# One weight chunk in four of the up-projections gets its low part from an accumulating DMA instead of VectorE

## The chip, the core and the metric

One core of a Trainium2 chip runs the kernel. The metric is the device time of one execution in microseconds. What is compared is the median of several runs.

## What is computed

One encoder layer on a residual stream `h` of 256 tokens by 2048 features, all in float32. The reference, cut to what matters here:

```python
f1 = swiglu_ffn(rms_norm(h, ffn1_pre_g), ffn1_w_in, ffn1_w_out)
h = h + 0.5 * rms_norm(f1, ffn1_post_g)
mix = hybrid_mixer(rms_norm(h, mix_pre_g), w_in, b_gate, sink_a, rpb_b, w_up_a, w_up_b, w_out)
h = h + rms_norm(mix, mix_post_g)
f2 = swiglu_ffn(rms_norm(h, ffn2_pre_g), ffn2_w_in, ffn2_w_out)
h = h + 0.5 * rms_norm(f2, ffn2_post_g)

# in hybrid_mixer, with attention outputs A and B of 256 x 1024 each
ya = A @ w_up_a            # 1024 x 2048: the up-projections
yb = B @ w_up_b            # 1024 x 2048
m = sigmoid(ga + bga) * ya + sigmoid(gb + bgb) * yb
return m @ w_out
```

The up-projections `w_up_a` and `w_up_b` are the only part that the change touches.

## The kernel before

**Split products.** TensorE multiplies float32r operands, so each float32 operand x is split into a rounded high part and a low part x - high. A product is the sum of three matmuls: high by high, high by low, and low by high (lines 1184 to 1186). Activations are split once. Weights are split as they come from HBM.

**Chunks.** A weight chunk is 128 rows by 512 columns (256 KB). All projections of the layer form one sequence of 1456 chunks, numbered by `c`. The up-projections are chunks `C_UP` to `C_UP + 63`: four column blocks `u`, in each 8 chunks of `w_up_a` and then 8 of `w_up_b`. For one chunk TensorE does six matmuls of 512 columns (two token tiles, three products), in `chunk()`.

**The path of a chunk, and its rings.**

1. SyncE (SP) loads two chunks at once, a piece of 512 KB, into `raw`, which has `RAW = 4` piece slots (line 349). A piece may be loaded when `lo_ready` counts the low parts of the piece four before it as formed (line 347). SP issues in program order, so what stands behind a waiting load waits too: later loads, and the store and fetch of turned blocks (lines 311 and 318).
2. ScalarE (ACT) writes the high part into `WH`, a ring of `WS = 8` chunks (line 555). It waits for the landing of the piece and, by `chunk_done`, for TensorE to be done with chunk c - 8.
3. VectorE (DVE) writes the low part, `raw - WH`, into `WL`, a ring of 8 (line 799), and counts it in `lo_ready`.
4. TensorE (PE) waits for `lo_ready` (line 1190) and multiplies.

So a piece slot turns over once in eight chunks, and ACT runs at most eight chunks ahead of TensorE.

**Other work around the up-projections.** ACT computes the sigmoids of the gates (line 731). DVE combines the two sides (`mix_a`, `mix_b`, lines 1083 to 1097) and turns the sum with 32x32 transposes into `Zmix` (line 855). SP stores that and fetches it back into `Ymix`, and ACT and DVE split it (lines 611 and 862). GpSimd (POOL) issues the loads of the gates' bias, two of 256 KB for each gate block (line 531); it has no other work from there until the mixer's norm. The order of all this is written out by hand in the loops of each engine.

Of the kernel before, what the change touches and what calls it, by code (L numbers as in the profile page):

```python
# [28 lines left out]
F32 = mybir.dt.float32  # L29
F32R = mybir.dt.float32r  # L30
ALU = mybir.AluOpType
ACT = mybir.ActivationFunctionType
AX = mybir.AxisListType

P = 128
# [18 lines left out]
RAW = 4  # L54
# [18 lines left out]
C_UP = C_GATE + GATE_BLOCKS * DC  # L73
C_WOUT = C_UP + OUT_BLOCKS * 2 * A_Q
# [59 lines left out]
def slots_of(c):  # L134

    return 2 * WS if any(n - WS <= c < n + 2 * WS for n in (C_QKV, C_F2IN)) else WS
# [4 lines left out]
    return norm + norm // 2 + 1 + (t if norm % 2 else 0)  # L141


def unit_tile(u):

    if u < 2 * SKEW:
        return u % SKEW, range(u // SKEW, u // SKEW + 1)
    return u - SKEW, range(TT)


def layer_kernel(nc, x, ffn1_pre_g, ffn1_w_in, ffn1_w_out, ffn1_post_g, mix_pre_g, w_in, b_gate,
# [4 lines left out]
    with ctx:  # L156
# [3 lines left out]
        def place(name, shape, dt, offset=None):  # L160
            size = int(np.prod(shape[1:])) * 4
            if offset is None:
                size = -(-size // 32) * 32
                offset = at[0]
                at[0] += size
            return nc.alloc_sbuf_tensor_at(name, shape, dt, offset=offset), offset

        h, _ = place("h", [P, TT, D], F32)
        XH, _ = place("XH", [P, DC, SEQ], F32R)
# [17 lines left out]
        psum_, _ = place("psum_", [P, 16, TT], F32)  # L187
        esink, _ = place("esink", [P, 16, TT], F32)
        rinv, _ = place("rinv", [P, 16, TT], F32)

        fg, _ = place("fg", [P, TT, D], F32, o_yl)
        gp_ffn, _ = place("gp_ffn", [P, D], F32, o_xl)
# [38 lines left out]
        def weight_hi(c):  # L231
            return (EH if in_second_ring(c) else WH)[:, c % WS, :]

        def weight_lo(c):
            return (EL if in_second_ring(c) else WL)[:, c % WS, :]
# [21 lines left out]
        def sem(name):  # L257
            return ctx.enter_context(nc.semaphore(name))
# [33 lines left out]
        probs_turned, probs_stored, probs_landed, y_done, y_hi, y_lo = map(  # L292
            sem, ["probs_turned", "probs_stored", "probs_landed", "y_done", "y_hi", "y_lo"])
        sig_ready = sem("sig_ready")
        dve_step = sem("dve_step")
        stored = sem("stored")

# [9 lines left out]
        def _(sp):  # L307
# [29 lines left out]
            def load(chunk, weights, first, chunks, block, more=0, units=None, di=0, at=0, z=Z, y=Y, gap=4):  # L337

                for k in range(0, chunks, 2):
                    if units is not None and k == at:  # L340
                        store_blocks(z, units, di)
                    if units is not None and k == at + gap:
                        fetch_blocks(y, units, di)
                    piece = (chunk + k) // 2
                    if piece >= RAW:

                        sp.wait_ge(lo_ready, 2 * (piece - RAW) + 2 + more)
                    src = weights[bass.ds(block, 1), first + k:first + k + 2, :, :].rearrange("b c p n -> p (b c) n")
                    sp.dma_start(raw[:, piece % RAW, :, :], src).then_inc(raw_landed[piece % RAW], 16)

# [116 lines left out]
        @block.gpsimd  # L467
        def _(pool):
            pool.memset(ident[:, :], 0.0).then_inc(ident_ready, 1)
            pool.wait_ge(ident_ready, 1)  # L470
            pool.affine_select(out=ident[:, :], in_=ident[:, :], compare_op=ALU.not_equal, fill=1.0, base=0,  # L471
                               pattern=[[-1, P]], channel_multiplier=1).then_inc(ident_ready, 1)

            def inverse_root(n):

                pool.wait_ge(consts_ready, 1)
                pool.wait_ge(ms_ready, roots_through(n))
                pool.tensor_tensor(rstd[:, n, :], ms[:, n, :], neghalf[:, :], ALU.pow).then_inc(rstd_ready, 1)

            def inverse_root_of(n, t):  # L480

                pool.wait_ge(ms_ready, roots_through(n, t))
                pool.tensor_tensor(rstd[:, n, t:t + 1], ms[:, n, t:t + 1], neghalf[:, t:t + 1], ALU.pow).then_inc(rstd_ready, 1)

            inverse_root(0)

            pool.wait_ge(xt_lo, DC)
            pool.memset(rpad[:, :], 0.0).then_inc(pad_zeroed, 1)
            pool.wait_ge(pad_zeroed, 1)
            for hd in range(B_H):  # L490
                pool.dma_start(rpad[hd * RPB_USED:(hd + 1) * RPB_USED, GRID_W - 16:GRID_W - 16 + RPB_C],
                               rpb_b[0, hd, 8 - ROWS:7 + ROWS, :]).then_inc(pad_landed, 16)
            pool.wait_ge(pad_landed, 16 * B_H)
            pool.dma_start(sink[:, :], sink_a.broadcast_to([P, A_Q])).then_inc(sink_landed, 16)

            for hd in range(B_H):

                pool.wait_ge(chunk_done, RPB_FIRST + hd * RPB_EVERY)
                rows = slice(hd * RPB_USED, (hd + 1) * RPB_USED)
                pool.dma_start(rscr[:].rearrange("(a c b) -> a c b", c=GRID_W, b=PADW)[rows],  # L500
                               rpad[rows, :].unsqueeze(1).broadcast_to([RPB_USED, GRID_W, PADW])).then_inc(pad_stored, 16)
            pool.wait_ge(pad_stored, 16 * B_H)

            pool.wait_ge(chunk_done, C_F1OUT)
            pool.dma_start(gp_ffn[:, :], ffn1_post_g.broadcast_to([P, D])).then_inc(post_gain_landed, 16)

            for t in range(TT):
                inverse_root_of(1, t)
            pool.wait_ge(chunk_done, C_QKV)
            pool.dma_start(distA[:, :, :], alibi_dist.rearrange("(t p) k -> p t k", p=P)).then_inc(masks_landed, 16)  # L510
            pool.dma_start(maskB[:, :, :], natten_mask.rearrange("(t p) k -> p t k", p=P)).then_inc(masks_landed, 16)
            inverse_root(2)

            for hd in range(B_H):
                for r in range(ROWS):

                    pool.wait_ge(chunk_done, C_QKV + hd * DC + 12 + 4 * r)
                    half = slice((r % 2) * GRID_W, (r % 2 + 1) * GRID_W)
                    first = (hd * RPB_USED + ROWS - 1 - r) * GRID_W * PADW + GRID_W - 1
                    src = bass.AP(rscr, first, [[PADW - 1, GRID_W], [GRID_W * PADW, ROWS], [1, GRID_W]])  # L520
                    dst = biasB[half, hd, r // 2, :].rearrange("p (a b) -> p a b", a=ROWS)
                    pool.dma_start(dst, src).then_inc(rpb_landed[hd], 16)

            for b in range(GATE_BLOCKS):

                pool.wait_ge(chunk_done, C_GATE + b * DC + 2)
                if b:
                    pool.wait_ge(gate_bias_landed, 16 * TT * b)
                cols = slice(b * NB, (b + 1) * NB)
                for t in range(TT):  # L530
                    pool.dma_start(gates[:, t, cols], b_gate[:, cols].broadcast_to([P, NB])).then_inc(gate_bias_landed, 16)

            pool.wait_ge(m_ready, TT * OUT_BLOCKS)
            pool.dma_start(gp_mix[:, :], mix_post_g.broadcast_to([P, D])).then_inc(post_gain_landed, 16)
            for t in range(TT):
                inverse_root_of(3, t)
            inverse_root(4)

            pool.wait_ge(chunk_done, C_F2OUT)
            pool.dma_start(gp_ffn[:, :], ffn2_post_g.broadcast_to([P, D])).then_inc(post_gain_landed, 16)  # L540
            for t in range(TT):
                inverse_root_of(5, t)
# [3 lines left out]
        def _(act):  # L546
            def split_hi(c, more=0):

                if c in (0, 2):
                    act.wait_ge(even_landed[c // 2], 16)  # L550
                elif c % 2 == 0 or c in (1, 3):
                    act.wait_ge(raw_landed[c // 2 % RAW], 16 * (c // 2 // RAW + 1) + more * (16 // (2 * RAW)))
                if c >= WS:
                    act.wait_ge(chunk_done, c - slots_of(c) + 1 + more)
                act.activation(weight_hi(c), raw[:, c // 2 % RAW, c % 2, :], ACT.Copy).then_inc(hi_ready, 1)  # L555

            def first_hi(c):
# [229 lines left out]
        def _(dve):  # L787
# [8 lines left out]
            def split_lo(c, more=0):  # L796

                dve.wait_ge(hi_ready, c + 1 + more)
                dve.tensor_tensor(weight_lo(c), raw[:, c // 2 % RAW, c % 2, :],  # L799
                                  weight_hi(c).bitcast(F32), ALU.subtract).then_inc(lo_ready, 1)  # L800

# [378 lines left out]
        def _(pe):  # L1180
# [7 lines left out]
            def chunk(c, b, hi, lo, first, last, more=0):  # L1188

                pe.wait_ge(lo_ready, c + 1 + more)  # L1190
                for t in range(TT):
                    mm = half(c, b, t, hi, lo, first, last)
                mm.then_inc(chunk_done, 1)
# [221 lines left out]
```

## Time and profile before

| | us |
|---|---|
| time, median of 3 runs | 2028.57 (2027.86 to 2028.58) |
| span of the profiled execution, first to last instruction | 2026.0 |
| TensorE busy in that span | 2017.0 |
| VectorE busy | 1236.9 |
| ScalarE busy | 1041.3 |
| GpSimd busy | 50.0 |

No time of its own is listed for the profiled execution beside its span. The span is 2.57 us under the median of the runs, and what lies before the first and behind the last instruction is in that difference. An engine's busy time is a sum over the whole execution. What a stage costs is read from the rows of that stage.

### The profile page before, as it was taken

What the parts mean: (1) busy time and instruction counts of PE and PEld (TensorE: products, weight loads), DVE (VectorE), ACT (ScalarE), POOL (GpSimd) and SP (SyncE); (2) the same over time, 40 slices, a digit from 0 to 9 for tenths busy, and PEclk for the clock granted to TensorE, in tenths of its full rate; (3) what the DMA queues carried; (4) which work ended last, traced back from release to release, by engine and by line L of the source; (5) the groups of instructions that cost most, each with busy time, mean ns of one, the idle gap of its engine ahead of it and who ended that gap; (6) DMA issues with size and microseconds to landing.
All of it is one profiled execution on the core that took longest, in us unless ns stands there. A gap on an engine that the chain in (4) does not pass through costs nothing.

```text
span 2026.0 us, 26524 instructions
## 1 busy us (share of the span) xinstructions
PE 2017.0 (100%) x8914; PEld 1671.0 (82%) x8914; DVE 1236.9 (61%) x1967; ACT 1041.3 (51%) x1829; POOL 50.0 (2%) x86
## 2 busy tenths in 40 slices
PE   9999999999999999999999999999999999999998
PEld 8888888888888888888888888888888888888886
DVE  6655555655555576667777676765556565555554
ACT  7445544555444564445444555655555555544443
POOL 1000000000000011110000000000000000000000
PEclk9999999999999999999999999999999999999999
DMA  8887777777666679987777787586777776776664
GB/s 299 236 231 223 214 220 222 222 221 250 195 191 196 194 225 268 257 250 213 230 230 229 220 248 232 187 257 211 215 215 211 232 215 214 217 231 195 195 190 145
DMA packets 262222, 448.07 MB, mean 221 GB/s; under 512 B 17656, under 2 KB 59896, under 8 KB 261760
## 3 DMA queue, kind: packets, MB, share of 16 engines
q1 hardware_dynamic: 257520, 435.09, 70.7%
q0 software_dynamic: 4336, 11.82, 2.9%
q8 instruction: 45, 0.74, 0.2%
q14 instruction: 33, 0.27, 0.0%
q10 hardware_dynamic: 288, 0.16, 0.0%
HBM read 419.47 MB, written 27.51 MB: 221 GB/s over the span
## 4 chain that ended last, share of the span: by engine, by line
PE 100%; DVE 0%; DVEq 0%; ACT 0%; issue 0%; POOL 0%; ACTq 0%; POOLq 0%
PE acc L1184 33%; PE acc L1186 33%; PE acc L1185 33%; PE tp L1308 1%; PE tp L1321 1%; PE tp L1331 0%; PE tp L1222 0%; DVE h L899 0%; PE acc L1231 0%; DVE fg L872 0%; DVEq L156 0%; ACT tmp L629 0%; PE acc L1237 0%; PE acc L1234 0%; POOL ident L471 0%
## 5 line engine op out<-in xcount | busy, mean ns | idle before, releaser
L799 DVE TENSOR_TENSOR WL<-raw,WH 128x512 fp32r<-128x512 f32 x1424 | 967.5, 690 | 756.7 <-ACT WH L555 754.7
L555 ACT ACTIVATE WH<-raw 128x512 fp32r<-128x512 f32 x1424 | 888.1, 630 | 932.7 <-PE acc L1186 830.7
L1184 PE MATMUL acc<-WH,XH 128*128 128x512 f32 x2030 | 793.9, 391 | 0.0
L1186 PE MATMUL acc<-WH,XL 128*128 128x512 f32 x2030 | 789.9, 389 | 0.0
L1185 PE MATMUL acc<-WL,XH 128*128 128x512 f32 x2030 | 789.9, 389 | 0.0
L1186 PEld LDWEIGHTS acc<-WH,XL 128*128 128x128 f32 x2030 | 381.1, 188 | 79.3
L1184 PEld LDWEIGHTS acc<-WH,XH 128*128 128x128 f32 x2030 | 381.2, 188 | 79.1 <-issue 0.5
L1185 PEld LDWEIGHTS acc<-WL,XH 128*128 128x128 f32 x2030 | 381.2, 188 | 78.5
L1184 PE MATMUL acc<-WH,MH 128*128 128x512 f32 x688 | 267.6, 389 | 0.0
L1185 PE MATMUL acc<-WL,MH 128*128 128x512 f32 x688 | 267.6, 389 | 0.0
L1186 PE MATMUL acc<-WH,ML 128*128 128x512 f32 x688 | 267.6, 389 | 0.0
L1184 PEld LDWEIGHTS acc<-WH,MH 128*128 128x128 f32 x688 | 129.2, 188 | 26.9
L1186 PEld LDWEIGHTS acc<-WH,ML 128*128 128x128 f32 x688 | 129.2, 188 | 26.8
L1185 PEld LDWEIGHTS acc<-WL,MH 128*128 128x128 f32 x688 | 129.2, 188 | 26.6
L1184 PE MATMUL acc<-WH,YH 128*128 128x512 f32 x128 | 50.0, 390 | 0.0
L1185 PE MATMUL acc<-WL,YH 128*128 128x512 f32 x128 | 49.8, 389 | 0.0
L1186 PE MATMUL acc<-WH,YL 128*128 128x512 f32 x128 | 49.8, 389 | 0.0
L855 DVE STREAM_TRANSPOSE Z<-tmp 128x512 f32<-128x512 f32 x58 | 37.9, 690 | 1.0
L846 DVE SCALAR_TENSOR_TENSOR tmp<-acc,rstd,tmp 128x512 f32<-128x512 f32 x44 | 30.9, 744 | 0.0
L862 DVE TENSOR_TENSOR ML<-Y,MH 128x512 f32 (+1 forms) x44 | 28.4, 688 | 0.0
L1185 PEld LDWEIGHTS acc<-WL,YH 128*128 128x128 f32 x128 | 24.0, 188 | 5.0
L1184 PEld LDWEIGHTS acc<-WH,YH 128*128 128x128 f32 x128 | 24.0, 188 | 5.0
(110 smaller groups left out, 647.6 us busy)
## 6 DMA issues: line engine op xcount, KB each, us to landing
raw<-in_ffn_w_in SPq DMA_DIRECT2D x350, 512.0 KB, 3.8
raw<-in_ffn_w_out SPq DMA_DIRECT2D x176, 512.0 KB, 3.6
raw<-in_w_in SPq DMA_DIRECT2D x136, 512.0 KB, 5.0
turned_blocks<-Z SPq DMA_DIRECT2D x33, 512.0 KB, 3.1
Y<-turned_blocks SPq DMA_DIRECT2D x132, 128.0 KB, 4.6
raw<-in_w_out SPq DMA_DIRECT2D x32, 512.0 KB, 4.2
raw<-in_w_up_a SPq DMA_DIRECT2D x16, 512.0 KB, 5.1
raw<-in_w_up_b SPq DMA_DIRECT2D x16, 512.0 KB, 4.6
```

Of the source, the lines that this page charges most:

```text
L555: act.activation(weight_hi(c), raw[:, c // 2 % RAW, c % 2, :], ACT.Copy).then_inc(hi_ready, 1)
L799: dve.tensor_tensor(weight_lo(c), raw[:, c // 2 % RAW, c % 2, :], weight_hi(c).bitcast(F32), ALU.subtract).then_inc(lo_ready, 1)
L846: dve.scalar_tensor_tensor(out=tmp[:, t, :], in0=acc[:, 2 * (b % 2) + t, :], scalar=rstd[:, norm, t:t + 1], in1=tmp[:, t, :], op0=ALU.mult ...
L855: dve.transpose(z[:, t, :].rearrange("p (j a s) -> p a j s", j=4, a=4), tmp[:, t, :].rearrange("p (a j s) -> p a j s", a=4, j=4)).then_inc ...
L862: dve.tensor_tensor(lo[:, bass.ds(first, 4), t * P:(t + 1) * P].rearrange("p a (i s) -> p a i s", i=4), y[:, t, :].rearrange("p (i a s) -> ...
L1184: pe.matmul(a, hi[:, tok], weight_hi(c), start=first, stop=False)
L1185: pe.matmul(a, hi[:, tok], weight_lo(c), start=False, stop=False)
L1186: return pe.matmul(a, lo[:, tok], weight_hi(c), start=False, stop=last)
L1308: mm = pe.matmul(tp[:, bank, t * SEQ:(t + 1) * SEQ], QT[:, qi, t * P:(t + 1) * P], QT[:, ki, :], start=True, stop=True)
L1321: mm = pe.matmul(y_bank(n), V[:, kt, v0:v0 + HD], prob_turned(n, kt), start=kt == 0, stop=kt == TT - 1)
```

## The change

Of the 64 chunks of the up-projections, the 16 with `c % 4 == 3` (`added(c)`; each is the second half of every other piece) get their low part in another way. ACT writes the negated rounded chunk into `WL`, before it writes the high part into `WH`. POOL then issues a DMA of 256 KB that adds the chunk in `raw` onto `WL` (`accum_op=ALU.add`), so that `WL` holds `raw - high`. DVE writes one column of a small tile in place of the subtraction, and counts `lo_ready` with it. TensorE waits for the DMA's landing (`low_added`, two semaphores in turn) before it multiplies with such a chunk. So does SP before it loads the piece that goes into the same slot of `raw`, and POOL before it issues the second DMA after it.

```diff
+def added(c):
+
+    return C_UP <= c < C_WOUT and c % 4 == 3
+
+
+def adds_before(c):
+
+    return sum(added(k) for k in range(C_UP, c))
...
+        counted, _ = place("counted", [P, 16], F32)
...
                         sp.wait_ge(lo_ready, 2 * (piece - RAW) + 2 + more)
+                        if added(2 * (piece - RAW) + 1):
+                            n = adds_before(2 * (piece - RAW) + 1)
+                            sp.wait_ge(low_added[n % 2], 16 * (n // 2 + 1))
...
+            for k in range(adds_before(C_WOUT)):
+                c = C_UP + 4 * k + 3
+                pool.wait_ge(negated, k + 1)
+                if k >= 2:
+                    pool.wait_ge(low_added[k % 2], 16 * (k // 2))
+                pool.dma_start(weight_lo(c), raw[:, c // 2 % RAW, 1, :], accum_op=ALU.add).then_inc(low_added[k % 2], 16)
...
+                if added(c):
+                    act.activation(weight_lo(c), raw[:, c // 2 % RAW, c % 2, :], ACT.Copy, scale=-1.0).then_inc(negated, 1)
                 act.activation(weight_hi(c), raw[:, c // 2 % RAW, c % 2, :], ACT.Copy).then_inc(hi_ready, 1)
...
                 dve.wait_ge(hi_ready, c + 1 + more)
+                if added(c):
+                    dve.memset(counted[:, adds_before(c):adds_before(c) + 1], 0.0).then_inc(lo_ready, 1)
+                    return
...
                 pe.wait_ge(lo_ready, c + 1 + more)
+                if added(c):
+                    k = adds_before(c)
+                    pe.wait_ge(low_added[k % 2], 16 * (k // 2 + 1))
```

On ACT, at the start of the up-projections, the high parts before the change stand one to a chunk, and every second one waits for a piece (`raw_landed`):

```order
L555 ACTIVATE WH<-raw 128x512 [waits chunk_done,raw_landed0]
L555 ACTIVATE WH<-raw 128x512 [waits chunk_done]
L555 ACTIVATE WH<-raw 128x512 [waits chunk_done,raw_landed1]
L555 ACTIVATE WH<-raw 128x512 [waits chunk_done]
L555 ACTIVATE WH<-raw 128x512 [waits chunk_done,raw_landed2]
```

In the changed kernel the same stretch of ACT reads as follows (L580 is the high part, L579 the negated copy).

```order
L580 ACTIVATE WH<-raw 128x512 [waits chunk_done,raw_landed0]
L580 ACTIVATE WH<-raw 128x512 [waits chunk_done]
L580 ACTIVATE WH<-raw 128x512 [waits chunk_done,raw_landed1]
L579 ACTIVATE WL<-raw 128x512 [waits chunk_done]
L580 ACTIVATE WH<-raw 128x512
L580 ACTIVATE WH<-raw 128x512 [waits chunk_done,raw_landed2]
```

One activation more stands ahead of the high part of every fourth chunk, and it is what releases POOL.

On SP, in the first two column blocks, the loads before the change wait only for `lo_ready`:

```order
L349 DMA raw<-in_w_up_b 128x2x512 [waits lo_ready] x3
L349 DMA raw<-in_w_up_a 128x2x512 [waits lo_ready] x4
L349 DMA raw<-in_w_up_b 128x2x512 [waits lo_ready] x4
L311 DMA turned_blocks<-Zmix 128x2x512 [waits blocks_turned]
L349 DMA raw<-in_w_up_a 128x2x512 [waits lo_ready] x2
```

In the changed kernel the same stretch of SP begins so.

```order
L365 DMA raw<-in_w_up_b 128x2x512 [waits low_added0,lo_ready]
L365 DMA raw<-in_w_up_b 128x2x512 [waits lo_ready]
L365 DMA raw<-in_w_up_b 128x2x512 [waits low_added1,lo_ready]
L365 DMA raw<-in_w_up_a 128x2x512 [waits lo_ready]
L365 DMA raw<-in_w_up_a 128x2x512 [waits low_added0,lo_ready]
```

Every second load now also waits for an accumulating DMA, and the load behind it stands behind that wait.

On POOL, behind the last loads of the gates' bias, the 16 new DMAs stand in a row:

```order
L547 DMA gates<-in_b_gate 128x512 [waits gate_bias_landed,chunk_done]
L547 DMA gates<-in_b_gate 128x512
L554 DMA WL<-raw 128x512 [waits negated] x2
L554 DMA WL<-raw 128x512 [waits low_added0,negated]
L554 DMA WL<-raw 128x512 [waits low_added1,negated]
```

Nothing that POOL did before moves; the new DMAs fill the stretch in which it waited for the mixer's norm.

## Rows read from the trace of the kernel before

**Rows 1.** The page: busy time of each engine, share of the span, instructions

```profile
PE 2017.0 (100%) x8914; PEld 1671.0 (82%) x8914; DVE 1236.9 (61%) x1967; ACT 1041.3 (51%) x1829; POOL 50.0 (2%) x86
```

**Rows 2.** Busy time by stretch, gates' end, up-projections: clock, DMA share, GB/s last

```profile
1100.00:1122.00 22.00, 22.00 (x99) 18.29 (x98) 16.77 (x34) 11.95 (x26) 1.06 (x2) 1.00 0.75 233
1122.00:1143.00 21.00, 21.00 (x95) 17.46 (x94) 12.73 (x21) 12.65 (x21) 0.00 (x0) 1.00 0.62 200
1143.00:1165.00 22.00, 22.00 (x99) 18.22 (x98) 15.23 (x24) 11.55 (x20) 0.00 (x0) 1.00 0.80 215
1165.00:1187.00 22.00, 22.00 (x99) 18.22 (x98) 16.48 (x26) 12.49 (x22) 0.00 (x0) 1.00 0.85 255
1187.00:1211.00 24.00, 24.00 (x108) 19.87 (x107) 18.11 (x30) 15.08 (x27) 0.00 (x0) 1.00 0.80 244
```

**Rows 3.** All waits from 1165 to 1187: total us, times, longest us

```profile
DVE WL L799 <- ACT WH L555: 5.9, 7, 1.7
ACT WH L555 <- DMA raw<-in_w_up_a: 5.1, 3, 2.2
ACT WH L555 <- PE acc L1186: 4.6, 8, 0.8
```

**Rows 4.** Groups of instructions in 1120 to 1212: busy us, mean ns, idle before

```profile
L799 DVE TENSOR_TENSOR WL<-raw,WH 128x512 fp32r<-128x512 f32 x66 | 43.4, 687 | 27.0 <-ACT WH L555 26.7
L555 ACT ACTIVATE WH<-raw 128x512 fp32r<-128x512 f32 x67 | 40.8, 628 | 38.3 <-PE acc L1186 25.5 <-DMA raw<-in_w_up_a 8.6 <-DMA raw<-in_w_out 4.2
```

**Rows 5.** Timeline of SP: start, duration, issues of loads merged

```profile
1123.97 0.37 SPq L349 DMA_DIRECT2D raw<-in_w_up_b  x1
...
1139.31 8.53 SPq L349 DMA_DIRECT2D raw<-in_w_up_b  x4
```

**Rows 6.** Timelines of ACT and DVE: start, duration, idle before and releaser

```profile
1122.58 0.63 ACT L555 ACTIVATE WH<-raw 128x512 fp32r<-128x512 f32 x1 [0.67 <-PE acc L1186]
...
1200.48 0.63 ACT L555 ACTIVATE WH<-raw 128x512 fp32r<-128x512 f32 x1 [0.67 <-PE acc L1186]
1202.71 1.15 ACT L555 ACTIVATE WH<-raw 128x512 fp32r<-128x512 f32 x2 [1.59 <-DMA raw<-in_w_out]
...
1123.25 0.69 DVE L799 TENSOR_TENSOR WL<-raw,WH 128x512 fp32r<-128x512 f32 x1 [0.61 <-ACT WH L555]
```

**Rows 7.** TensorE's matmuls of the up-projections: ns min/median/max, first and last start

```profile
L1184 PE MATMUL acc<-WH,YH x128: 389/389/580, 1122.4 to 1210.5; 128*128 128x512 f32 x128
```

**Rows 8.** Loads of weights issued from 1120 to 1212: KB, median us to landing

```profile
raw<-in_w_up_b SPq DMA_DIRECT2D x14, 512.0 KB, 4.1
raw<-in_w_up_a SPq DMA_DIRECT2D x12, 512.0 KB, 5.9
```

**Rows 9.** The gates' bias loads (line 531): durations on POOL, and landing

```profile
L531 POOL DMA_DIRECT2D gates<-in_b_gate x16: 537/537/566, 927.1 to 1102.6; - x16
...
DMA to landing us min/median/max: 3.8/4.9/6.3
```

**Rows 10.** DMA issues of the whole execution: count, KB each, median us to landing

```profile
turned_blocks<-Z SPq DMA_DIRECT2D x33, 512.0 KB, 3.1
...
out_h<-h SPq DMA_DIRECT2D x8, 256.0 KB, 2.4
...
rpb_padded<-rpad POOLq DMA_DIRECT2D x8, 222.2 KB, 8.9
...
distA<-in_alibi_dist POOLq DMA_DIRECT2D x1, 256.0 KB, 3.3
maskB<-in_natten_mask POOLq DMA_DIRECT2D x1, 256.0 KB, 3.5
```

**Rows 11.** The queue of SP's DMAs: packets, MB, share of 16 engines' span

```profile
q1 hardware_dynamic: 257520, 435.09, 70.7%
```

More of the change, by code:

```diff
@@ L294, in layer_kernel @@
         sig_ready = sem("sig_ready")
+        negated, low_added = sem("negated"), [sem("low_added0"), sem("low_added1")]
         dve_step = sem("dve_step")
```

## The prediction

> **What bounds the kernel now.** I read the busy times first. TensorE is busy for 2017.0 of 2026.0 us [rows 1], so an edit can shorten the run only where TensorE waits. Then the stretches: in the up-projections, from 1122 to 1211 us, TensorE is busy for the whole of each stretch at full clock [rows 2]. The waits say the same: ACT waits for TensorE and for late pieces, DVE waits for ACT, and TensorE stands in no row [rows 3]. DVE, which the change relieves, is busy for 62.55 of 89 us there (12.73 + 15.23 + 16.48 + 18.11) [rows 2] and spends 27.0 us waiting for ACT [rows 4]. Nothing is to be gained on this path; the question is what the new path of every fourth chunk delays.
>
> Two clocks of the ring decide that. **The period:** four loads of SP take 8.53 us from the start of the first to the end of the last, which lasts 0.37, so they start every 2.72 us [rows 5]. A chunk takes TensorE 1.36 us, and a slot of `raw` has to turn over in 8 x 1.36 = 10.88 us. **The lead:** ACT starts the last chunk of the up-projections at 1200.48; the next row already waits for the first piece of the output projection [rows 6]. TensorE's last high-by-high matmul there starts at 1210.5 [rows 7] and is the fourth of its chunk's six, 0.68 us after the chunk's start, which is 1209.8. So from ACT's start a chunk has 9.3 us until TensorE needs it.
>
> Before the change both clocks have room. ACT starts a chunk at 1122.58, DVE ends its low part at 1123.25 + 0.69 = 1123.94 [rows 6], and SP issues the load into the freed slot at 1123.97 [rows 5], 1.39 us after ACT's start. The loads of the up-projections land after 4.1 us (`w_up_b`) and 5.9 us (`w_up_a`) [rows 8]. ACT wants the first of the new chunks seven chunks later, at 9.52 us: 1.39 + 5.9 = 7.3 fits on the median. ACT has waited up to 2.2 us for a late piece all the same [rows 3], which the lead of 9.3 us swallows.
>
> **The change part by part.**
>
> DVE loses 16 subtractions of 0.69 us (11 us) and gains 16 writes of one column. This is worth nothing, because it lies beside TensorE's work and DVE waits there anyway. ACT gains 16 activations of 0.63 us, 10 us in 89; it idles for 38.3 us there [rows 4], so its total is no bound, but in each chunk concerned the 0.63 us counts in the sums below. POOL issues 16 DMAs. Its DMA of the same size took it 0.54 us [rows 9], and it has 5.44 us between two. It did nothing in these four stretches [rows 2], and nothing that it did before is queued behind the new waits until the mixer's norm.
>
> The cost is the round trip of a slot of `raw`. In it stand, one behind the other: the negated copy 0.63, the accumulating DMA from issue to landing (A), SP's load from issue to landing (L), the high part of the piece's first chunk 0.63, and again the negated copy. The hand-offs were 0.03 to 0.04 us each [rows 5, 6], 0.1 together. The turn takes 1.36 + A + L and must fit in 10.88.
>
> A is not in the trace; no DMA there accumulates. The nearest rows are POOL's DMAs of 256 KB: 3.3 and 3.5 us for the masks [rows 10], 3.8 to 6.3 with a median of 4.9 for the gates' bias [rows 9], whose last pair ran in a stretch as crowded as these (a DMA share of 0.75, here 0.62 to 0.85) [rows 2]. An accumulation also has to read its destination. 256 KB more cost a store from SBUF 3.1 - 2.4 = 0.7 us [rows 10]. So A is at least 3.3, and I take 4.9 + 0.7 = 5.6; at most I take 8.9, what POOL's slowest DMA of about this size took (222 KB in 8.9) [rows 10].
>
> L is 4.1 to 5.9, and half of the 16 waiting loads are of each kind, so 5.0. The accumulations use the same engines. 435.09 MB of SP's queue took 70.7% of 2026 us [rows 11], that is 0.86 us for 256 KB on all 16. If half of that falls in the way of a load, L is 5.4.
>
> With these, a turn takes 1.36 + 5.6 + 5.4 = 12.36 us, 1.48 more than 10.88. Chunks 3, 11, ..., 59 share one slot, 7, 15, ..., 63 the other. Both chains run side by side, in order on SP and ACT, so they lose the same time together and not twice. Eight uses make seven turns: 7 x 1.48 = 10.4 us of delay for ACT. The first of it is covered by the lead: 9.3 - 0.63 - 0.1 - 5.6 = 3.0 us. **TensorE waits for 10.4 - 3.0 = 7.4 us** in sum, from about the third turn on. Behind the last added chunk the output projection's chunks go the old way and ACT catches up, but time that TensorE has lost does not return.
>
> One published rule speaks against this sum. The trace's row is the gates' bias, 4.9 us for 256 KB [rows 9]. The Trainium skill, "DMA: Bandwidth & Descriptors", section "Anatomy of one DMA", gives a GpSimd DMA as about 2.0 us plus its bytes at 436 GB/s: an estimate of 2.6 us. By that rule a turn would take about 9.4 us and TensorE would wait for nothing. The trace does not agree: even the quickest of these DMAs took 3.3 us [rows 10], so I keep the rows.
>
> **The rivals.**
>
> *The turn fits (not slower).* The accumulation reads and writes SBUF alone, and its landing may be as quick as the masks' 3.3 to 3.5 us [rows 10]. The turn then takes 1.36 + 3.5 + 5.4 = 10.3 us. The point where it decides: 7 turns of (1.36 + A + 5.4 - 10.88) use up the lead of 8.6 - A at A = 4.7; with L = 4.1 it lies at 5.8. For it: 4.9 is close to 4.7. Against it: the second read, and that the gates' bias moved beside traffic no denser than this. The time stays at 2028.6. The rule of the Trainium skill's page "DMA: Bandwidth & Descriptors" in "Anatomy of one DMA" leads here.
>
> *The accumulation is far slower than a copy.* If the adding costs the DMA engines as much again as their slowest pattern here, A is 8.9 [rows 10]. A turn takes 1.36 + 8.9 + 5.4 = 15.7, 4.8 too much, seven times 33.5, and no lead is left (9.3 - 0.7 - 8.9 = -0.3): about +34 us, 2062. For it: nothing in the trace bounds such a DMA. Against it: POOL's rows of long lines lie at 3.3 to 6.3.
>
> *The DMA engines become the bound.* From 1143 to 1211 they are busy for 0.80, 0.85 and 0.80, about 55.5 of 68 us [rows 2]. Some 12.5 accumulations at 0.86 us add 10.8 and just fit; with two passes each (a read of the source, a read of the destination) they add 21.5, and 77 us of work in 68 cost +9 us, 2037.6. The Trainium skill, "Collectives: The Full Stack", section "The bandwidth ceiling", says that an add in the DMA engines needs two source reads and so runs at half the rate of a copy. No row here shows an add, so this is open. Against it: part of the busy share is waiting for memory, not moving of bytes.
>
> *Faster.* TensorE would have to run its matmuls closer together with less traffic beside them. In stretches where DVE is busy for 12.73 of 21 and for 18.11 of 24 us it did 95 and 108 of them, 0.221 and 0.222 us each [rows 2]: no such effect, and 2028 at best.
>
> **How the numbers follow.** The forecast is 2028.6 + 7.4 = 2036.0 us; its span by the sum is 2026.0 + 7.4 = 2033.4. Its own range takes A from 4.9 to 7.0 (6.3 + 0.7): 1.8 to 18.6 us more, 2030.4 to 2047.2. Chances: forecast 0.45, of which 0.05 lies within 0.2% (4 us, which is about what a measurement of this kernel can tell from no change); the turn fits 0.25; the slow accumulation 0.17; the DMA engines 0.10; faster 0.03. So slower 0.40 + 0.17 + 0.10 = 0.67, the same 0.30, faster 0.03. The range reaches from the turn that fits to just under the slow accumulation's time: 2027.8 to 2060.
>
> **What the profile after would show.** A is read from the landing of the DMAs onto `WL`; the forecast wants 5 to 7 us. If the ring of `raw` is the cause, ACT's waits for `w_up_a` and `w_up_b` grow several times over, SP's waits for the accumulating DMA are long, and the loads go out in pairs, because the second stands behind the first one's wait. TensorE should wait only at chunks 3, 7, 11 and so on, not in the first two turns of the ring and then for about 1.5 us a turn. If A alone is too long, TensorE waits from the first added chunk on. If the DMA engines are the bound, their share stands near 1 in all the stretches and L grows with A. The prediction is wrong if A is under 4.5 us (no wait) or over 8; and the sum is wrong, even with the right total, if TensorE's waits lie anywhere but at the added chunks.

## The result, and the profile after

| | us |
|---|---|
| before, median of 4 runs | 2028.57 (2027.86 to 2028.60) |
| changed, median of 4 runs | 2041.89 (2039.80 to 2046.98) |
| ratio | 1.0070 (95% interval 1.0056 to 1.0084) |
| span of the profiled execution of the changed kernel | 2040.6 (before 2026.0) |

The kernel became 13.3 us slower. The direction and the range were right; the size was 7.4 us in the forecast.

The busy times of the page answer to [rows 1]. VectorE has lost 11 us of work, and TensorE now is busy for 6.6 us more although it does the same matmuls:

```profile
PE 2023.6 (99%) x8914; PEld 1673.4 (82%) x8914; DVE 1226.2 (60%) x1967; ACT 1045.4 (51%) x1845; POOL 63.9 (3%) x102
```

The busy time by stretch answers to [rows 2] (granted clock, DMA share and GB/s are the last three columns):

```profile
1122.00:1143.00 21.00, 21.00 (x95) 17.47 (x94) 9.98 (x20) 14.40 (x26) 3.39 (x4) 1.00 0.80 213
1143.00:1165.00 22.00, 22.00 (x99) 18.23 (x98) 12.26 (x22) 11.43 (x21) 2.66 (x4) 1.00 0.86 241
1165.00:1187.00 22.00, 18.82 (x72) 15.01 (x71) 11.47 (x21) 12.64 (x24) 2.61 (x3) 0.84 0.85 239
1187.00:1211.00 24.00, 22.95 (x100) 18.15 (x99) 12.42 (x24) 12.18 (x24) 3.34 (x4) 1.00 0.84 222
1211.00:1225.00 14.00, 11.83 (x46) 9.29 (x45) 6.88 (x12) 6.22 (x13) 1.01 (x2) 0.88 1.03 303
```

Two losses are to be read here. TensorE idles: 22 - 18.82, 24 - 22.95 and 14 - 11.83 make 6.4 us. And it is slow: 72, 100 and 46 matmuls at the 0.222 us of the stretches of before would take 16.0, 22.2 and 10.2 us; they took 18.82, 22.95 and 11.83, which is 5.2 us more. Of these, 4.4 us lie in the two stretches whose granted clock is 0.84 and 0.88; the other 0.75 us lie in one at 1.00. This says where TensorE's time went. Whether TensorE set the pace there is asked further down.

TensorE's waits over the whole execution (total us, times, longest) say what it waited for. The second row stands in the kernel before too; the third lies in the output projection.

```profile
PE acc L1212 <- DMA WL<-raw: 6.0, 3, 3.2
PE tp L1362 <- POOL ident L487: 1.5, 1, 1.5
PE acc L1212 <- DVE WL L827: 1.4, 1, 1.4
PE acc L1212 <- DVE counted L825: 0.4, 1, 0.4
```

The accumulating DMAs and the loads, issued from 1120 to 1226, answer to [rows 8] (KB, median us to landing):

```profile
raw<-in_w_up_b SPq DMA_DIRECT2D x15, 512.0 KB, 5.2
raw<-in_w_up_a SPq DMA_DIRECT2D x12, 512.0 KB, 6.1
WL<-raw POOLq DMA_DIRECT2D x15, 256.0 KB, 5.1
```

SP's and ACT's longest waits, from 1120 to 1226 and to 1230, show the held slot (total us, times, longest). Before the change ACT waited for `w_up_a` 8.6 us from 1120 to 1212 [rows 4].

```profile
SPq L363 <- DMA WL<-raw: 74.0, 12, 10.5
...
ACT WH L580 <- DMA raw<-in_w_up_a: 19.6, 7, 4.4
```

All 16 accumulations by their line (duration on POOL, then the landing):

```profile
L554 POOL DMA_DIRECT2D WL<-raw x16: 860/869/919, 1118.7 to 1212.9; - x16
...
DMA to landing us min/median/max: 3.3/5.2/7.7
```

One turn of a slot can be followed through the timelines (start, duration, idle time before and its releaser). ACT and SP first:

```profile
1117.78 0.63 ACT L579 ACTIVATE WL<-raw 128x512 fp32r<-128x512 f32 x1 [0.67 <-PE acc L1214]
...
1153.48 0.62 ACT L579 ACTIVATE WL<-raw 128x512 fp32r<-128x512 f32 x1
...
1167.41 0.63 ACT L580 ACTIVATE WH<-raw 128x512 fp32r<-128x512 f32 x1 [4.42 <-DMA raw<-in_w_up_a]
1167.95 0.62 ACT L579 ACTIVATE WL<-raw 128x512 fp32r<-128x512 f32 x1
...
1206.74 0.63 ACT L580 ACTIVATE WH<-raw 128x512 fp32r<-128x512 f32 x1 [4.23 <-DMA raw<-in_w_up_b]
1207.28 2.18 ACT L756 ACTIVATE gates<-gates 128x512 f32<-128x512 f32 x4
1209.37 0.61 ACT L579 ACTIVATE WL<-raw 128x512 fp32r<-128x512 f32 x1
...
1155.35 5.76 SPq L365 DMA_DIRECT2D raw<-in_w_up_a  x2
```

Then POOL and TensorE:

```profile
1154.39 0.86 POOL L554 DMA_DIRECT2D WL<-raw  x1 [4.66 <-ACT WL L579]
...
1168.86 0.87 POOL L554 DMA_DIRECT2D WL<-raw  x1 [8.65 <-ACT WL L579]
...
1172.13 0.39 PE L1214 MATMUL acc<-WH,YL 128*128 128x512 f32 x1
1175.71 0.77 PE L1212 MATMUL acc<-WH,YH 128*128 128x512 f32 x1 [3.18 <-DMA WL<-raw]
1176.27 0.63 PE L1213 MATMUL acc<-WL,YH 128*128 128x512 f32 x1
```

The landings of single DMAs: the accumulation issued at 1154.39, the load at 1160.74 and the accumulation at 1168.86.

```profile
DMA to landing us min/median/max: 6.3/6.3/6.3
...
DMA to landing us min/median/max: 6.6/6.6/6.6
...
DMA to landing us min/median/max: 6.7/6.7/6.7
```

ACT negates chunk 27 at 1153.48. POOL issues at 1154.39, and the DMA lands at 1160.7. SP's second load of the merged row starts at 1155.35 + 5.76 - 0.37 = 1160.74, right then, and lands at 1167.3. ACT forms the high part of chunk 34 at 1167.41 and negates chunk 35 at 1167.95: this turn took 14.47 us. POOL's DMA lands at 1175.6, and TensorE, which had nothing from 1172.5 on, starts chunk 35 at 1175.71. Over the seven turns of this slot, from 1117.78 to 1209.37, the mean is 13.1 us, where TensorE uses eight chunks in 10.88.

### The profile page after: what moved, and what is told of

It is laid out like the page before. It is cut to its first block, busy times and chain, and to the rows that moved or that the text cites. A ratio compares the mean times of both kernels' runs of the same rounds, so it can differ in the third digit from the quotient of the medians.

```text
span 2040.6 us, 26601 instructions
## 1 busy us (share of the span) xinstructions
PE 2023.6 (99%) x8914; PEld 1673.4 (82%) x8914; DVE 1226.2 (60%) x1967; ACT 1045.4 (51%) x1845; POOL 63.9 (3%) x102
## 4 chain that ended last, share of the span: by engine, by line
PE 93%; DMA 4%; issue 1%; DVE 1%; SPq 0%; ACT 0%; POOL 0%; DVEq 0%; POOLq 0%; ACTq 0%
PE acc L1212 31%; PE acc L1214 30%; PE acc L1213 30%; DMA WL<-raw 2%; DMA raw<-in_w_up_a 1%; DMA raw<-in_w_out 1%; PE tp L1339 1%; PE tp L1352 1%; SPq L331 0%; DMA turned_blocks<-Zmix 0%; DVE WL L827 0%; ACT WH L580 0%; PE tp L1362 0%; PE tp L1253 0%; DVE h L927 0%
## 5 line engine op out<-in xcount | busy, mean ns | idle before, releaser
L827 DVE TENSOR_TENSOR WL<-raw,WH 128x512 fp32r<-128x512 f32 x1408 | 956.2, 690 | 770.5 <-ACT WH L580 768.9
L580 ACT ACTIVATE WH<-raw 128x512 fp32r<-128x512 f32 x1424 | 885.3, 630 | 939.9 <-PE acc L1214 787.7
L1214 PEld LDWEIGHTS acc<-WH,YL 128*128 128x128 f32 x128 | 25.0, 196 | 5.4
```

Of the source, the lines that this page charges most:

```text
L1214: return pe.matmul(a, lo[:, tok], weight_hi(c), start=False, stop=last)
```

## The experiments

Two theories stood against each other, beside a third. The diffs are cut to the lines that matter. **Round trip:** the held slot of `raw` turns too slowly. **Traffic:** 4 MB more on the DMA engines delay all the loads. **Direct:** TensorE simply waits for each landing, whatever the ring does. All ratios are against the kernel before, run beside it on the same chip (2028.1 to 2028.2 us).

**The slot freed early, with a copy by VectorE.**

```diff
-                        if added(2 * (piece - RAW) + 1):
-                            n = adds_before(2 * (piece - RAW) + 1)
-                            sp.wait_ge(low_added[n % 2], 16 * (n // 2 + 1))
...
-                pool.wait_ge(negated, k + 1)
+                pool.wait_ge(lo_ready, c + 1)
...
-                pool.dma_start(weight_lo(c), raw[:, c // 2 % RAW, 1, :], accum_op=ALU.add).then_inc(low_added[k % 2], 16)
+                pool.dma_start(weight_lo(c), spare[:, k % 4, :], accum_op=ALU.add).then_inc(low_added[k % 2], 16)
...
-                    dve.memset(counted[:, adds_before(c):adds_before(c) + 1], 0.0).then_inc(lo_ready, 1)
+                    dve.tensor_copy(spare[:, adds_before(c) % 4, :], raw[:, c // 2 % RAW, c % 2, :]).then_inc(lo_ready, 1)
```

> The accumulation reads a copy: VectorE copies the chunk from raw to a spare tile in place of the one-column write, the DMA adds from there, and the load into the slot of raw no longer waits for the DMA. Round trip theory (the held slot of raw turns too slowly): A leaves the turn, and from ACT's start to the landing it is 0.6 + 0.6 + 0.7 + 0.3 + 5.2 = 7.4 us of 9.3, so TensorE hardly waits: 2028 to 2031. Traffic theory (4 MB more on the DMA engines delay every load): the DMAs are all still there, so about 2040 as in the changed kernel. Direct theory (TensorE simply waits for each accumulation's landing, ring or no ring): 7 us of waits stay, 2036 or more.

Measured: 2033.42 us (2031.24 to 2035.57), ratio 1.0025 (1.0015 to 1.0035). About 8 of the 13.3 us are gone with SP's wait, so the hold is the larger part. But none of the three came out as written: TensorE still waited four times, 3.9 us in sum, 1.5 at most, for the landing. The accumulations now took 6.5 us (4.6 to 9.6), probably because the loads beside them were no longer held back. VectorE's work on the outputs may also have made the copy late; the next run looks at that.

**The same with the copy on ACT.**

```diff
+                    act.activation(spare[:, adds_before(c) % 4, :], raw[:, c // 2 % RAW, c % 2, :], ACT.Copy).then_inc(negated, 1)
...
-                pool.wait_ge(lo_ready, c + 1)
+                pool.wait_ge(negated, 2 * (k + 1))
```

> As the first one, but ACT makes the spare copy, right behind the negated one, so that the accumulation no longer stands behind VectorE's work on the outputs. Round trip theory: from ACT's start to the landing 1.3 + 0.3 + 6.5 = 8.1 us of 9.3, no wait of TensorE inside the up-projections over 0.5 us. What is left is the traffic beside the loads, which may make it wait once at chunk 16 of the output projection, as in the run with traffic alone: 2029 to 2036. Direct theory: waits at added chunks stay at 4 us or more in sum, as with VectorE's copy.

Measured: 2034.15 us (2033.35 to 2036.29), ratio 1.0030 (1.0019 to 1.0041). Inside the up-projections TensorE waited five times for a landing, 2.8 us in sum and 0.8 at most, and once for 1.2 us at chunk 16 of the output projection. The landing took 6.9 us here (5.7 to 9.1), so some chunks exceed their 9.3 us even without the ring: 1.3 + 0.3 + 9.1 = 10.7. The direct theory is true of a small part. Freeing the slot takes away more than half of the loss, whichever engine makes the copy, and not all of it.

**Traffic alone**, beside the kernel before.

```diff
+            for k in range(16):
+                c = C_UP + 4 * k + 3
+                pool.wait_ge(hi_ready, c + 1)
+                if k >= 2:
+                    pool.wait_ge(low_added[k % 2], 16 * (k // 2))
+                pool.dma_start(spareL[:, k % 2, :], spare[:, :], accum_op=ALU.add).then_inc(low_added[k % 2], 16)
```

> The kernel before, beside which GpSimd issues 16 accumulating DMAs of 256 KB between two tiles that nothing else uses, each when ACT has done the fourth, eighth, ... chunk. Nobody waits for them. Round trip theory: loads land somewhat later but a turn without A has 3 us to spare: 2028.6, at most 2030. Traffic theory: most of the 13 us: 2035 to 2042.

Measured: 2036.46 us (2033.62 to 2036.99), ratio 1.0039 (1.0025 to 1.0053). The round trip theory, which gave 2030 at most, failed here, and the traffic theory got the size but not the place. The up-projections by the stretches view, and TensorE's and ACT's waits from 1218 to 1240, in the output projection:

```profile
1122.20:1211.00 88.80, 88.80 (x394) 73.63 (x393) 59.81 (x96) 48.38 (x84) 13.02 (x15) 1.00 0.94 258
...
ACT WH L573 <- DMA raw<-in_w_out: 14.0, 4, 12.3
...
PE acc L1202 <- DVE WL L817: 3.5, 1, 3.5
```

Inside the up-projections TensorE does not wait at all, with the DMA engines at 0.94. It waits once, at chunk 16 of the output projection. Why there, SP's timeline of the kernel before shows:

```profile
1218.10 0.37 SPq L311 DMA_DIRECT2D turned_blocks<-Zmix  x1
1224.15 1.81 SPq L318 DMA_DIRECT2D Ymix<-turned_blocks  x4
1226.00 1.99 SPq L349 DMA_DIRECT2D raw<-in_w_out  x4
```

There the order of SP puts a store, the wait for it and its fetch ahead of the next load, with nothing between. SP stands still for 6 us, and ACT waited 7.4 us for that load already before the change, just covered by the lead. With traffic the store goes out at 1222.27 and not at 1218.10, because VectorE turns the block late, behind low parts whose loads came late; and ACT waits 12.3 us. Behind its wait of 3.5 us TensorE runs at a granted clock of 0.50 from 1236.4 to 1241.4, which costs some 2.5 us more. The two make 6.0 of the 6.4 us by which the span of this trace is longer.

**Three quarters of the traffic**: `range(12)`, so that the last column block has none.

> The kernel before beside 12 in place of 16 accumulating DMAs that nobody waits for: the last four, in the last column block, are left away. If traffic costs time only by making the last store of turned blocks late, behind which SP loads chunk 16 of the output projection, TensorE does not wait there any more: 2028 to 2030. If traffic has a price per DMA, three quarters of the 8 us are left: 2034.

Measured: 2029.91 us (2028.28 to 2032.54), ratio 1.0009 (1.0000 to 1.0019). The loss falls from 8.4 to 1.8 us, not to 6, so the loss does not go by the number of DMAs. Most of it comes with the traffic in the last column block, ahead of that store. Not all does: in the profiled execution, one of the slower ones at 2031.97 us, TensorE still waits for 1.8 us at chunk 16, where the expectation had no wait. Its other waits, 1.2 us, lie before 800 us, where no DMA had been added.

**Eight accumulations in one slot, and eight over both.**

```diff
-    return C_UP <= c < C_WOUT and c % 4 == 3
+    return C_UP <= c < C_WOUT and (c - C_UP) % 8 == 3
```

```diff
-    return C_UP <= c < C_WOUT and c % 4 == 3
+    return C_UP <= c < C_WOUT and (c - C_UP) % 16 in (3, 15)
```

> Only chunks 3, 11, 19, ..., 59 of the up-projections are added by DMA: 8 in place of 16, all in the same slot of raw. Round trip theory: that slot still makes seven turns of about 12.4 to 13 us against 10.9, as the two chains of the changed kernel lose the same time side by side: 2033 to 2042. Traffic theory or a fixed price per DMA: half the loss or less, 2029 to 2035.

> Again 8 chunks, but 3, 15, 19, 31, 35, 47, 51, 63: each of the two slots of raw is held in every other turn only. Round trip theory: a turn of 13 us and one of 8 fit in 21.8 us, TensorE waits for less than 2 us: 2028 to 2031. Traffic theory or a fixed price per DMA: as with 8 in one slot.

Measured: 2036.67 us (2034.62 to 2037.51) in one slot, ratio 1.0040 (1.0026 to 1.0054); 2030.23 us (2029.22 to 2034.06) over both, ratio 1.0013 (1.0004 to 1.0023). The number of DMAs is the same, and 8.6 us stand against 2.1. So the loss goes with consecutive turns of one slot and not with the number of DMAs. Half of the DMAs in one slot lose more than half of what 16 lose, though not all of it: the held slot turned in 12.1 us here, and in 13.1 with both slots held. But the trace of the one-slot run shows TensorE's largest wait not at an added chunk: 4.0 of 5.8 us are at chunk 16 of the output projection. The chain that ended last reaches it, from 1158 to 1240, through SP's fetches of turned blocks, late loads and VectorE's outputs, and through no accumulating DMA. How much of the 4.0 us the held slot handed on is not shown.

**One wait alone**, in the kernel before: six small writes by GpSimd, for which TensorE waits ahead of chunk 35.

```diff
+            pool.wait_ge(chunk_done, C_UP + 35)
+            for k in range(6):
+                pool.memset(spare[:, :], 0.0).then_inc(held, 1)
+                pool.wait_ge(held, k + 1)
...
+                if c == C_UP + 35:
+                    pe.wait_ge(held, 6)
```

> The kernel before, in which TensorE waits once, before chunk 35 of the up-projections, for six small writes of GpSimd, some 3.5 us; no DMA is added and the computation is whole. If the fall of the clock belongs to the wait itself, the row after the wait shows a granted clock of 0.5 for some us and the run loses about 3.5 + 3.4 = 7 us: 2035. If the clock fell for another reason (DMA traffic, the load beside it), only the wait is lost: 2032.

Measured: 2033.73 us (2033.35 to 2034.91), ratio 1.0027 (1.0018 to 1.0037). TensorE's timeline at the wait, and stretches in and behind it (granted clock third from the end):

```profile
1175.71 0.47 PE L1191 MATMUL acc<-WH,YH 128*128 128x512 f32 x1 [3.65 <-POOL spare L538]
...
1171.90:1175.60 3.70, 0.16 (x1) 0.00 (x0) 3.56 (x7) 2.71 (x5) 3.15 (x6) 1.00 0.12 45
1176.40:1179.60 3.20, 3.20 (x9) 2.43 (x8) 0.69 (x1) 0.63 (x1) 0.00 (x0) 0.50 0.81 238
1180.00:1187.00 7.00, 7.00 (x33) 5.75 (x32) 3.24 (x5) 3.16 (x5) 0.00 (x0) 1.00 0.92 227
```

The wait costs 3.65 us, and behind it TensorE runs at a granted clock of 0.50, its lower level of 1.2 GHz, for at least 3.2 us: 9 matmuls where 14 to 15 fit. The loss is 5.6 us, not the 7 expected, as the stretch was little more than half as long as the longest of the changed kernel. No DMA was added, so a wait alone brings the lower clock. Hardly anything else holds TensorE up here, so the lower clock costs time on top of the wait.

**A plain copy in place of the accumulation**: `accum_op` left out, so that the low part is missing.

> The changed kernel with a plain copy of the chunk in place of the accumulation, so that the low part is left out and the raw chunk stands in its place; all waits stay. If the second read costs what the prediction took for it (0.7 us), the DMAs land after 4.5 in place of 5.2 us, the turns shorten by about 1 us and the time is 2031 to 2037. If adding costs nothing over copying, the time is that of the changed kernel, 2040 to 2043.

Measured: 2037.09 us (2036.79 to 2039.13), ratio 1.0045 (1.0028 to 1.0062). The copies land after 4.8 us against 5.2, so the adding costs 0.4 us and not 0.7:

```profile
L554 POOL DMA_DIRECT2D WL<-raw x16: 528/528/534, 1118.2 to 1209.5; - x16
...
DMA to landing us min/median/max: 2.3/4.8/7.2
```

TensorE waited 5.8 us in sum for the copies, 2.2 at most, and the clock stayed at 1.00 throughout the stage. The run is 4.8 us faster than the changed kernel, but that is not shown to be the clock: by ACT's negated copies the held slot turned in 12.6 us on average, and in 13.1 in the changed kernel, which makes 3.4 us over seven turns.

**A small DMA under the same hold**: 16 columns of each row, most of the low part left out.

```diff
-                pool.dma_start(weight_lo(c), raw[:, c // 2 % RAW, 1, :], accum_op=ALU.add).then_inc(low_added[k % 2], 16)
+                pool.dma_start(weight_lo(c)[:, 0:16], raw[:, c // 2 % RAW, 1, 0:16], accum_op=ALU.add).then_inc(low_added[k % 2], 16)
```

> The changed kernel, but each DMA adds 16 columns only (64 bytes to a row), so that most of the low part is left out of those chunks; every wait, the negated copies and the order stay. It parts the length of the hold from the hold itself. Round trip theory: A falls to 2 to 3 us, a turn takes 1.36 + 0.3 + 2.5 + 5.0 = 9.2 us, under 10.9, and TensorE does not wait: 2028 to 2029. If the waits of SP, the hand-offs or ACT's 16 activations cost time by themselves, it stays over 2030.

Measured: 2033.55 us (2030.79 to 2035.53), ratio 1.0026 (1.0016 to 1.0035). The expectation failed on A. A DMA of 8 KB took nearly as long as one of 256 KB:

```profile
DMA to landing us min/median/max: 2.0/4.5/6.4
```

With A = 4.5 and the loads at 4.0 and 4.6 us a turn would take 1.36 + 0.3 + 4.5 + 4.3 = 10.5 us, just under 10.88. But ACT's negated copies for this slot stand at 1117.30 and, seven turns later, at 1201.25: 12.0 us a turn. So the sum lacks a term, which the next section finds. TensorE waited for 1.7 us in the up-projections and 1.5 at chunk 16 of the output projection. Whether the hand-offs cost time by themselves this run can't tell, as the hold hardly became shorter.

**The hold doubled** by a copy ahead of the accumulation.

```diff
+                pool.dma_start(spare[:, k % 2, :], raw[:, c // 2 % RAW, 1, :]).then_inc(copied, 16)
+                pool.wait_ge(copied, 16 * (k + 1))
                 pool.dma_start(weight_lo(c), raw[:, c // 2 % RAW, 1, :], accum_op=ALU.add).then_inc(low_added[k % 2], 16)
```

> The changed kernel with the hold doubled: GpSimd first copies the chunk from raw to a tile that nothing reads, waits for the landing, and then adds as before. The low parts are whole. Round trip theory: A is some 4.8 + 5.5 = 10 us, a turn takes 1.36 + 0.5 + 10 + 5.5 = 17.4 us, 6.5 too much, seven times 45 us, and what the falls of the clock add: 2070 to 2090. Traffic theory: 4 MB more of copies, twice the loss at most: 2045 to 2055.

Measured: 2065.45 us (2062.27 to 2068.02), ratio 1.0186 (1.0169 to 1.0203), 37 us more. Copy and accumulation landed after 3.5 and 4.9 us, the loads after 4.5 and 4.7. With these a turn takes 1.36 + 0.4 + 8.4 + 4.6 = 14.8 us; by ACT's negated copies it was 14.9. That is 3.9 to 4.1 too much, seven times 27 to 28 us, with no lead left. TensorE's waits:

```profile
PE acc L1217 <- DMA WL<-raw: 18.1, 10, 5.4
PE acc L1217 <- DVE WL L832: 6.0, 3, 2.8
```

Of the 6.0 us, 2.0 are at chunk 16 of the output projection. In four stretches at a granted clock of 0.50 the matmuls took some 7 us more. The waits and this make 31 of the 36 us by which the span is longer; the rest is not assigned. Under 2070 the run is only because A and L were smaller than I had written.

**The changed kernel again.**

> The changed kernel again, beside the two others on one chip and with a second trace: 2038 to 2045. If the round trip theory and the clock make up the time, the waits at added chunks, the one at chunk 16 of the output projection and half the length of the stretches at a clock of 0.5 add up to what the span is over that of before, within 1 us; if something else costs time, a part is missing.

Measured: 2042.09 us (2041.35 to 2045.96), ratio 1.0074 (1.0057 to 1.0090), span 2040.9. TensorE's waits, and the two stretches of low clock:

```profile
PE acc L1212 <- DMA WL<-raw: 7.5, 3, 3.8
...
PE acc L1212 <- DVE WL L827: 2.6, 1, 2.6
...
1164.40:1167.60 3.20, 3.20 (x9) 2.53 (x8) 2.49 (x4) 0.50 (x1) 0.00 (x0) 0.50 0.70 225
1191.70:1194.90 3.20, 3.20 (x8) 2.52 (x9) 2.49 (x4) 0.81 (x2) 0.00 (x0) 0.50 0.63 215
```

7.5 us at added chunks, 2.6 at chunk 16 of the output projection and half of the 6.4 us at low clock make 13.3 of the 14.9 us by which the span is longer. The other 1.6 us are over the 1 us that the expectation allowed. A part is how the rows count: idle time starts at the end of a matmul, which lasts 0.39 us, while in a dense stretch the next one starts 0.23 us behind it, so each of the four waits costs 0.16 us more than its row. The rest is not assigned.

## Why the prediction was right, and where not

**What bounds the kernel, and the worth of VectorE's relief.** Right. VectorE's busy time fell by 10.7 us and nothing came of it.

**The round trip of the slot.** Right as a mechanism, and shown by the two runs with eight accumulations, by the doubled hold and by the freed slot. Its size was not right in its parts. Seven turns took 91.6 us (1117.78 to 1209.37), and the sum had 7 x 12.36 = 86.5. In these turns the accumulations took 39.3 us from issue to landing, 5.6 each as forecast, and the loads 33.0, 4.7 each where 5.4 were forecast. All the rest was to take 7 x 1.36 = 9.5 us and took 19.3. The hand-off to POOL took 0.29 us (ACT ends at 1154.10, POOL issues at 1154.39) and not 0.04. The largest part is a term that the sum left out: ACT computes the sigmoids of the gates, 2.18 us, between a piece's high part and the negated copy in the third, fifth and seventh of these turns (the rows at 1206.74 to 1209.37 show the seventh). That is 6.3 us together. In both traces of the changed kernel these three turns are 2.5 us longer, on average, than the second, fourth and sixth. This is read from the timelines; no run moves the sigmoids away.

With the measured turn the sum comes out. ACT is delayed by 91.6 - 7 x 10.88 = 15.4 us. TensorE's transposes in the first turn take 1.7 us of that, and the lead 9.3 - 0.63 - 0.29 - 4.8 = 3.6, so TensorE should reach chunk 59 about 10 us late. Up to there it lost 6.4 us in waits and 3.6 in slower stretches. The waits alone, 6.4 us in one trace and 7.5 in the other, are close to the 7.4 of the forecast, but that is luck: loads that were too long in the sum and sigmoids that it left out lie on opposite sides, and the lower clock took up time in which TensorE would have waited. The waits lie at chunk 35 and behind, or 27 and behind: from the third or fourth turn on, and in lumps of 0.4 to 3.8 us, not 1.5 us in each.

**What the clock did.** The sum took a wait to cost its own length. Behind some waits TensorE ran at 0.50 of its clock for a while, which took 4.4 us in the profiled execution and 3.2 in the second trace. The run with one wait of 3.65 us and no DMA shows that a wait alone brings it, and that it then costs time on top. The Trainium skill, "TensorE: Matmul & The Clock Gate", section "Part 1: The HAM clock gate", says that a TensorE that has been idle falls to half its clock and comes back after a spell of work. This case's traces agree, with 0.50 behind waits of 2.2, 2.9, 3.2 and 3.8 us in the changed kernel. The wait's length alone does not decide: the run with copies waited for 2.2 us too, and its clock stayed at 1.00.

In the changed kernel, however, the lower clock set the pace nowhere in the up-projections. The chain that ended last (start, us) leaves TensorE at 1117.8 and comes back to it at 1247.05, at chunk 16 of the output projection:

```profile
1117.78 0.64 ACT WL L579
...
1201.25 5.97 DMA WL<-raw
1207.28 0.37 SPq L365
...
1232.13 6.58 DMA turned_blocks<-Zmix
...
1247.05 0.50 PE acc L1212
```

Between them lie the held slots, SP's loads and fetches, and the last store. ACT did not wait for TensorE at all from 1146 to 1228. In the second trace the chain is away from TensorE from 1140.8 to 1247.5, and both stretches of low clock lie in between. So at full clock TensorE would have waited longer by as much, and the run would have ended at the same time, as far as the chain shows; no run tests it.

**The step "behind the last added chunk the output projection's chunks go the old way and ACT catches up".** It failed. SP meets a store, its wait and its fetch ahead of the load of chunk 16, and what ACT and VectorE are late by is handed on there: 1.4 and 2.6 us in the two traces, 3.5 with traffic alone. I had read the stage that the change edits, and not the next place where its margin is used up. By my own words the sum was wrong in this: a wait of TensorE lies elsewhere than at an added chunk.

**The rivals.** The turn does not fit. The accumulation is not far slower than a copy: 0.4 us in the landing. The DMA engines as the bound were half right: traffic alone costs 8.4 us, but mostly through one late store, and TensorE does not wait in the up-projections with the engines at 0.94. What part of the changed kernel's 1.4 to 2.6 us at chunk 16 is traffic and what is the ring's delay stays open. Nothing became faster.

**The two rules.** The Trainium skill, "DMA: Bandwidth & Descriptors", section "Anatomy of one DMA", gives a fixed part of about 2.0 us, and by it the estimate was 2.6 us. The DMA of 8 KB took 2.0 to 6.4 us beside a running stream of loads, so the rule holds here only for the quickest. The Trainium skill, "Collectives: The Full Stack", section "The bandwidth ceiling", gives ReduceScatter, whose add needs two source reads, half the bandwidth of AllGather, which copies. From 1118 to 1212 the software queue took 22.1% of 94 us for 3.67 MB of accumulations, and 15.1% for 4.20 MB of copies:

```profile
q0 software_dynamic: 2016, 3.67, 22.1%
```

and in the run with copies

```profile
q0 software_dynamic: 2304, 4.20, 15.1%
```

That is 1.48 against 0.89 us of all 16 engines for each 256 KB, 1.7 times as much: for the engines' time the trace is near the rule, though the landing was only 0.4 us later.

## What to carry to other kernels

A buffer that a slower path holds longer is priced by its round trip against the time in which the consumer uses the whole ring. Only the excess per turn counts, the lead pays for the first of it, and holding the same slot in consecutive turns is what adds up. Read from the timeline what else an engine does between two steps of the turn: here sigmoids stood in three turns out of seven. A lower clock behind a wait adds time where TensorE sets the pace, as in the run with one wait; where a ring sets it, it takes up time that would be waited anyway. And look for the next place after the stage where the program's order leaves little margin.

## What the runs showed of the hardware unexpectedly

The time to landing of a GpSimd DMA beside the weight stream hardly depended on its size, at 128 rows each: 4.5 us at the median for 8 KB, 4.8 for a copy of 256 KB, 5.2 for an accumulation of 256 KB. In the runs in which no load waited for an accumulation, the same accumulation took 6.5 to 6.9 us; the loads beside it are the likely cause.

An accumulating DMA takes GpSimd 0.87 us to issue, whether it moves 256 KB or 8 KB, and a copy 0.53.
